# Closing part of a decoder layer: sigmoids, squares and the last norm's products dealt out anew over three engines

### Which function is being tuned?

```python
x = x + jnp.dot(jnp.concatenate([a, b], axis=-1), w_out[i])
x = x + hier_moe(rms_norm(x, g_ffn[i]), ...)          # 32 experts, all weights read
gate = jax.nn.sigmoid(jnp.dot(rms_norm(x, g_ple[i]), w_ple_gate[i]))
x = x + jnp.dot(p[i], w_ple_proj[i]) * gate
return rms_norm(x, g_final)                           # x / sqrt(mean(x*x) + eps) * g_final
```

### What was edited?

ScalarE takes the last two sigmoids one after the other, loads the root's table, and only then squares the third piece. The squares of the last two pieces go to VectorE (`tensor_tensor_reduce`), which also adds up the partial sums. GpSimd multiplies the first three pieces by `g_final`, each as soon as its x is ready, in place of one. ScalarE scales those three halves by the reciprocal; VectorE makes only the last half of the output in one step.

```diff
--- before.py
+++ after.py
@@ -227,6 +227,7 @@
         w_in_first = sem("w_in_first_half")
         gain_ps, gain_ready = sem("gain_ps"), sem("gain_ready")
         x_added, copied_act = sem("x_added"), sem("copied_act")
+        summed_up = sem("final_squares_summed_up")
         slice_ps, slice_act, slice_added, x_sliced = map(sem, ("slice_ps", "slice_act", "slice_added", "x_sliced"))
         main_s = {n: sem("m_" + n) for n in names}
         more_s = {n: sem("o_" + n) for n in names}
@@ -403,7 +404,7 @@
             for t in range(TILES):
                 for half in range(2):
 
-                    sp.wait_ge(*((final_out_act, 1) if (t, half) == (1, 0) else (final_out, min(2 * t + half + 1, 3))))
+                    sp.wait_ge(*((final_out, 1) if (t, half) == (1, 1) else (final_out_act, 2 * t + half + 1)))
                     sp.dma_start(out_dram[t][:, 512 * half:512 * half + 512], half_of(h_sb, t, half)
                                  ).then_inc(out_done, 16)
             sp.wait_ge(out_done, 16 * 2 * TILES)
@@ -607,21 +608,38 @@
             def square_piece(n):
 
                 t, lo, hi, bank = PIECES[n]
-                square(3, t, n - 2 * t, x_sb[:, t, lo:hi], final_x, n + 1)
+                act.wait_ge(final_x, n + 1)
+                act.wait_ge(squared, 6 + TILES * SLICES + n)
+                act.activation(scratch[:, 0:hi - lo], x_sb[:, t, lo:hi], ACT.Square,
+                               accum_out=sum_sq[:, 10 + n:11 + n]).then_inc(squared, 1)
+
+            def root_of_final(t):
+
+                act.wait_ge(summed_up, t + 1)
+                act.activation(root[:, 6 + t:7 + t], sum_sq[:, 8 + t:9 + t], ACT.Sqrt, scale=1.0 / D, bias=eps[:, 0:1]
+                               ).then_inc(rooted, 1)
+
+            def scale_out(t, half):
+
+                act.wait_ge(inverted, 7 + t)
+                act.wait_ge(gained, 2 * t + half + 1)
+                act.activation(half_of(h_sb, t, half), half_of(h_sb, t, half), ACT.Copy, scale=rstd[:, 6 + t:7 + t]
+                               ).then_inc(final_out_act, 1)
 
             open_piece(0)
-            for n in range(1, len(PIECES)):
-                open_piece(n)
-                if n == len(PIECES) - 1:
-                    load_table(ACT.Sqrt)
-                square_piece(n - 1)
-            square_piece(len(PIECES) - 1)
-            for t in range(TILES):
-                root_of(3, t)
-            act.wait_ge(gained, 1)
-            act.wait_ge(inverted, 8)
-            act.activation(half_of(h_sb, 1, 0), half_of(h_sb, 1, 0), ACT.Copy, scale=rstd[:, 7:8]
-                           ).then_inc(final_out_act, 1)
+            open_piece(1)
+            square_piece(0)
+            open_piece(2)
+            square_piece(1)
+            open_piece(3)
+            open_piece(4)
+            load_table(ACT.Sqrt)
+            square_piece(2)
+            root_of_final(0)
+            scale_out(0, 0)
+            scale_out(0, 1)
+            root_of_final(1)
+            scale_out(1, 0)
 
 
         @block.gpsimd
@@ -678,8 +696,9 @@
             pool.dma_start(g_final_row, a["g_final"].rearrange("(o n) -> o n", o=1)).then_inc(gain_row_in, 16)
 
             pool.wait_ge(gain_ready, 1)
-            pool.wait_ge(final_x, 3)
-            pool.tensor_tensor(half_of(h_sb, 1, 0), half_of(x_sb, 1, 0), g_final[:, 0:512], ALU.mult).then_inc(gained, 1)
+            for n, (t, lo, hi, _) in enumerate(PIECES[0:3]):
+                pool.wait_ge(final_x, n + 1)
+                pool.tensor_tensor(h_sb[:, t, lo:hi], x_sb[:, t, lo:hi], g_final[:, lo:hi], ALU.mult).then_inc(gained, 1)
 
 
         @block.vector
@@ -953,20 +972,18 @@
                 dve.wait_ge(opened, n + 1)
                 done(dve.tensor_tensor(gate, gate, ple[t][:, lo:hi], ALU.mult))
                 dve.tensor_tensor(x_part, x_part, gate, ALU.add).then_inc(final_x, 1)
-                if n == 2:
-                    base_of(3, 0)
-            base_of(3, 1)
-            dve.wait_ge(squared, squares(3, 1) + 2)
-            dve.wait_ge(based, 7)
-            column = sum_column(3, 1, 1)
-            dve.scalar_tensor_tensor(out=base[:, 7:8], in0=sum_sq[:, column:column + 1], scalar=1.0 / D,
-                                     in1=base[:, 7:8], op0=ALU.mult, op1=ALU.add).then_inc(based, 1)
-            for t in range(TILES):
-                scale = invert(3, t)
-                for half in range(t, 2):
-                    dve.scalar_tensor_tensor(out=half_of(h_sb, t, half), in0=half_of(x_sb, t, half), scalar=scale,
-                                             in1=g_final[:, 512 * half:512 * half + 512], op0=ALU.mult,
-                                             op1=ALU.mult).then_inc(final_out, 1)
+                if n > 2:
+                    dve.wait_ge(final_x, n + 1)
+                    done(dve.tensor_tensor_reduce(gate, x_part, x_part, 1.0, 0.0, ALU.mult, ALU.add,
+                                                  sum_sq[:, 10 + n:11 + n]))
+                if n == 3:
+                    dve.wait_ge(squared, 6 + TILES * SLICES + 2)
+                    dve.tensor_reduce(sum_sq[:, 8:9], sum_sq[:, 10:12], AX, ALU.add).then_inc(summed_up, 1)
+            invert(3, 0)
+            dve.wait_ge(squared, 6 + TILES * SLICES + 3)
+            dve.tensor_reduce(sum_sq[:, 9:10], sum_sq[:, 12:15], AX, ALU.add).then_inc(summed_up, 1)
+            dve.scalar_tensor_tensor(out=half_of(h_sb, 1, 1), in0=half_of(x_sb, 1, 1), scalar=invert(3, 1),
+                                     in1=g_final[:, 512:1024], op0=ALU.mult, op1=ALU.mult).then_inc(final_out, 1)
 
 
         @block.tensor
```

### What did one profiled run look like?

One profiled execution on the slowest core, in us unless ns is written; L12 is line 12 of the kernel. 1 busy time (PEld: TensorE's weight loads), 2 busy tenths in 40 slices (PEclk: granted clock), 3 DMA queues, 4 the chain that ended last, 5 costly groups with the idle time before them and its releaser, 6 DMA issues.

```text
span 596.9 us, 6305 instructions
## 1 busy us (share of the span) xinstructions
PE 443.2 (74%) x2664; PEld 216.2 (36%) x2664; DVE 68.8 (12%) x193; ACT 83.6 (14%) x212; POOL 22.4 (4%) x40
## 2 busy tenths in 40 slices
PE   8999999999867566656575646674676566957993
PEld 7887555552322123213221312141123221513561
DVE  2002221440100010001000000000000000200006
ACT  5002133531010001000100010000000100102135
POOL 0107102000000000000000000000000000000000
PEclk9999999999998688867877888688877986999998
DMA  8997968659999999999999999999999999999901
GB/s 340 394 325 281 388 246 298 232 179 410 424 422 430 426 429 427 425 431 426 429 427 426 430 426 430 427 428 430 426 430 423 426 429 426 412 395 373 364 31 70
DMA packets 36921, 223.75 MB, mean 375 GB/s; under 512 B 4920, under 2 KB 13792, under 8 KB 26528
## 3 DMA queue, kind: packets, MB, share of 16 engines
q1 hardware_dynamic: 35328, 217.87, 88.9%
q0 software_dynamic: 1568, 5.52, 2.6%
HBM read 222.32 MB, written 1.06 MB: 374 GB/s over the span
## 4 chain that ended last, share of the span: by engine, by line
PE 48%; DMA 42%; DVE 2%; SPq 2%; issue 2%; ACT 2%; DVEq 0%; ACTq 0%
DMA ring<-in_w_down 20%; PE psum L1259 14%; DMA ring<-in_w_up 12%; DMA ring<-in_w_gate 9%; PE psum L1018 7%; PE psum L1239 5%; PE psum L1062 4%; PE psum L1438 4%; PE psum L1212 3%; PE psum L1022 2%; PE psum L1339 2%; SPq L360 1%; PE psum L1161 1%; PE psum L1406 1%; DMA x_sb<-in_x 1%
## 5 line engine op out<-in xcount | busy, mean ns | idle before, releaser
L1259 PE MATMUL psum<-ring,bias_area 128*32 128x512 f32 x1088 | 155.8, 729 | 111.4 <-DMA ring<-in_w_down 50.5
L1259 PEld LDWEIGHTS psum<-ring,bias_area 128*32 128x32 f32 x1088 | 40.5, 129 | 202.9 <-issue 200.5
L1018 PE MATMUL psum<-hT,ring 128*128 128x256 f32 x192 | 42.0, 380 | 0.8 <-ACT hT L450 0.8
L1212 PEld LDWEIGHTS psum<-pool_area,h_sb 128*128 128x128 f32 x256 | 32.6, 205 | 18.0 <-issue 18.0
L1018 PEld LDWEIGHTS psum<-hT,ring 128*128 128x128 f32 x192 | 36.3, 190 | 6.3 <-ACT hT L450 1.0
L1212 PE MATMUL psum<-pool_area,h_sb 128*128 128x128 f32 x256 | 34.5, 292 | 3.8 <-issue 3.8
L1339 PE MATMUL psum<-qk_area,pool_area 128*128 128x512 f32 x56 | 25.7, 601 | 6.3 <-DVE qk_area L897 6.3
L1438 PE MATMUL psum<-ring,bias_area 128*128 128x512 f32 (+1 forms) x80 | 29.5, 512 | 1.0 <-ACT bias_area L587 1.0
L1062 PE MATMUL psum<-ring,hT 128*128 128x512 f32 x64 | 29.6, 598 | 0.0
L1239 PE MATMUL psum<-ring,bias_area 128*32 128x512 f32 x208 | 24.1, 595 | 1.5 <-DVE bias_area L715 0.9
L450 ACT ACTIVATE bias_area<-psum,gains 128x128 f32<-128x128 f32 x32 | 9.2, 368 | 102.1 <-PE psum L1212 102.1
(11 more groups left out here) (194 smaller groups left out, 329.3 us busy)
## 6 DMA issues: line engine op xcount, KB each, us to landing
ring<-in_w_down SPq DMA_DIRECT2D x32, 2048.0 KB, 16.8
ring<-in_w_gate SPq DMA_DIRECT2D x31, 2048.0 KB, 19.3
ring<-in_w_up SPq DMA_DIRECT2D x30, 2048.0 KB, 18.5
ring<-in_w_in SPq DMA_DIRECT2D x3, 2048.0 KB, 17.5
ring<-in_w_out SPq DMA_DIRECT2D x2, 2048.0 KB, 10.7
ring<-in_w_ple_gate SPq DMA_DIRECT2D x4, 1024.0 KB, 16.6
ring<-in_w_in SPq DMA_DIRECT2D x2, 1024.0 KB, 7.4
x_sb<-in_x SPq DMA_DIRECT2D x2, 512.0 KB, 3.6
```

What stands on the lines that cost most here:

```text
L1018: return pe.matmul(psum[:, chunk_bank[m], half:half + SEQ], w[c // 2][:, c % 2, P * m:P * m + P], hT[:, c, :], start=(c == 0 and m % 2 == ...
L1212: last = pe.matmul(psum[:, 6 + half, P * (c % 4):P * (c % 4) + P], eighths(h_sb, t, c), select[:, t, :, :], start=(t == 0), stop=(t == 1))
L1259: last = pe.matmul(psum[SLOTS * e:SLOTS * e + SLOTS, bank, :], lhsT[:, SLOTS * e:SLOTS * e + SLOTS], slots[e][:, lo:lo + 512], start=start ...
```

### How long did it take before?

| | before |
|---|---|
| median of 3 runs | 599.43 us (598.91 to 600.58) |
| profiled execution, its own time | 598.75 us |
| its span in the profile | 596.9 us |
| TensorE busy | 443.2 us (74%) |
| VectorE busy | 68.8 us (12%) |
| ScalarE busy | 83.6 us (14%) |
| GpSimd busy | 22.4 us (4%) |
| last arithmetic instruction ends | 593.75 us |

### What did the forecast say?

The prediction took the closing part's chain over ScalarE and VectorE as the bound: its end at about 593.2 us without stalls, 595.35 with them, 1.6 us later than 593.75. It forecast 600.9 us, range 599.5 to 602.1.

### Did it help?

Change in run time: +0.42%.

The kernel after the change takes 602.3 us in the median of 13 runs (600.41 to 605.18), the kernel before 600.18 us in 13 runs beside them (598.84 to 602.65). The ratio is 1.0042 with a 95% interval of 1.0025 to 1.0059: slower, by 1.5 to 3.5 us.

What follows compares the result with a forecast made beforehand.

Steps and rivals of the forecast that it cites:

- The main cause of the slow-down: Closing part: GpSimd's products and VectorE's additions exclude each other; three such products, each costing about 0.95 us.
- That GpSimd gets its turn in the gap behind a multiplication: Closing part: each GpSimd product goes in between VectorE's multiplication and its addition, costing about 0.95 us.
- That the old stall was free: Closing part before the change: the stall of 0.95 us on VectorE's 256-column addition hid behind the table load.
- What the rest of the change gains: Closing part without stalls: the last scaling ends at about 593.2 us, 0.5 us earlier than before.
- The sum over the closing part: End of the closing part: last scaling at 595.35 us, stated as 593.75 + 1.6 us, stores behind unchanged.
- the first reciprocal stand behind the last piece's square: Closing part, VectorE: last square ends near 592.5 us, first reciprocal follows at 592.7, two scalings at 594.2.
- the base and the scatter put on it: Whole kernel: 599.43 us from three runs as starting time; forecast 600.9 us, range 599.5 to 602.1.

### Why was the prediction wrong, and where it held?

The forecast was 600.9 us, with a range up to 602.1, and a slow-down of over 0.3% was given 0.35 against 0.61 for no change beyond 0.3%. Measured were 602.3 us, 0.2 us above the range, and a ratio of 1.0042. "The closing part" is the stretch from the start of the first sigmoid behind the experts to the end of the last arithmetic instruction.

**The main cause of the slow-down was named and holds.** While GpSimd multiplies x by `g_final`, VectorE's addition of two operands in SBUF stands still, and each such meeting costs VectorE 0.95 us. The change makes three of them out of one, on the chain that sets the end. With the products taken out of the new kernel its closing part fell from 13.15 to 10.62 us, and its time to 600.15 us, no slower than the old one's 600.49 beside it; with two unused products put into the old kernel it rose from 11.52 to 13.11 us, and the time by 0.44% (0.21 to 0.67). The Trainium skill, SBUF — State Buffer, section "Who interferes with whom", says that a VectorE instruction with two SBUF inputs contends with a GpSimd instruction that reads SBUF, because VectorE's second input comes over the read interface that both share. This case's traces agree: additions of 0.69 us took 1.65, beside ScalarE instructions that kept their 0.63 us for a square of 512 columns. A pair of rows from the pooling mixer of the old kernel agrees too. There a VectorE instruction with one operand in PSUM and one in SBUF was issued in the middle of a GpSimd sum and took the 0.42 us that it takes with GpSimd idle (at 71.84 us):

```profile
57.62 0.73 POOL L656 TENSOR_TENSOR pool_area<-pool_area 128x256 f32<-128x256 f32 x1
...
57.91 0.42 DVE L754 CUSTOM_DVE_ANT_0 attn_area<-psum,bias_area 128x256 f32<-128x256 f32 x1
```

No run moved an operand of the stalled additions themselves.

**That GpSimd gets its turn in the gap behind a multiplication: held.** The forecast had each product slip in between a VectorE multiplication and the addition behind it. Each product is released while VectorE is in a multiplication; it waits for that one to end, goes next, and the addition waits for it. All three times the product ended 1.13 or 1.14 us after the multiplication, and the addition 0.54 or 0.55 us later, or 0.28 with half the columns.

**That the old stall was free: held, by the timeline.** Before the change one addition already took 1.37 us in place of 0.42. It ended at 589.20 us, and the square that needed it could not start before 589.83, as ScalarE was loading a table until 589.81. The last addition, put off with it, ended at 589.98, and its square had to wait for ScalarE until 590.52. The old kernel without its one product was not run.

**What the rest of the change gains: under-counted.** With all three products taken out, the closing part is 0.90 us shorter than before. This is what the rest of the change (sigmoid and table load ahead of a square, two squares on VectorE, three scalings on ScalarE) gains without stalls. I had counted 0.5 us.

**The sum over the closing part: held, in part by luck.** The last arithmetic was to end 1.6 us later; measured from the first sigmoid on it ends 13.15 - 11.52 = 1.63 us later. But two terms of it were off and cancelled: the gain without stalls was 0.90 us, not 0.5, and the three stalls cost 2.53 us (13.15 - 10.62), not the 2.15 that the forecast's own two ends, 593.2 us without stalls and 595.35 with them, leave for them. Along the way the stalled additions were to end at 586.7, 588.9 and 590.5 us and ended at 586.82, 589.09 and 590.83, so the third was 0.33 us late; the last scaling was to end at 595.35 and ended at 595.44. Of each such lateness 0.09 us is the later start of the closing part. The stores behind take 3.13 us to the end of the span, against 3.15 before. The forecast also had the first reciprocal stand behind the last piece's square; with the reciprocal moved ahead of the last addition the closing part took 12.30 us, so this order costs 0.85 us beside the stalls.

**The step that failed is the base and the scatter put on it.** The forecast stood on 599.43 us, the median of three runs. Thirteen runs gave 600.18 us, 29 runs 600.49, so the base was 0.75 to 1.06 us low, and 0.75 of the 1.4 us that I missed by are that. The rest, 0.65 us, is the difference of the medians, 2.1 us, against the 1.5 us that the forecast added to its base (its own sum said 1.6). The closing part doesn't hold that rest: it was 1.63 us longer. The fastest run of each differs from the other's by 1.57 us (600.41 against 598.84).

What lies ahead of the closing part scatters by more than the change is worth. In the five profiled executions the first sigmoid started at 582.23, 582.32, 584.07, 585.29 and 587.34 us, over code that no edit touched. The later it started, the lower TensorE's granted clock had been from 540 to 579 us.

| profiled execution | granted clock, 540 to 579 us | first sigmoid | closing part | against before |
|---|---|---|---|---|
| before | 1.00 | 582.23 us | 11.52 us | |
| after | 0.99 | 582.32 us | 13.15 us | +1.63 us |
| after, products left out | 0.90 | 585.29 us | 10.62 us | -0.90 us |
| before, two products added | 0.93 | 584.07 us | 13.11 us | +1.59 us |
| after, first reciprocal ahead | 0.87 | 587.34 us | 12.30 us | +0.78 us |

So whether the median's surplus over 1.63 us is scatter or a small effect of its own stays open: the interval, 1.5 to 3.5 us, includes 1.63. The old kernel with two products added shows such a surplus too, 2.7 us in the medians against 1.59 in the closing part. And with a sum of 1.6 us against a bound of 1.8 us (0.3% of 600), 0.61 for "within 0.3%" leaned on a margin of 0.2 us that the base and the scatter could not carry; the chances of the two outcomes should have been near even, and the range should have gone 1 us higher.

### What carries over to other kernels?

Before an elementwise product goes to GpSimd, look at what VectorE does in that moment: if its operations read two SBUF operands, as here, the product costs VectorE almost its whole length (0.95 us for 512 columns), while GpSimd's busy share of 4% still looks like room. A stall that is free because another engine is loading a table or waiting is no measure of what the second and third will cost. Where a change acts in the last 12 us of 600, compare that stretch in the traces, from a fixed event to the end, and take the base from many runs: here three runs were 0.75 us off, while the stretch agreed with the sum to 0.03 us, two errors of 0.4 us in it having cancelled.

### What did the runs show of the hardware that had not been expected?

- The same instructions ahead of the closing part ran up to 5.1 us apart (first sigmoid at 582.23 and 587.34 us). Nearly all of it arises between 541 and 558 us: ScalarE made the same copy at 541.50 and 541.30 us, and a later one at 552.92 and 558.04. A table of stretches shows the granted clock there; the columns are the stretch, its length, the busy time and instructions of TensorE, its weight loads, VectorE, ScalarE and GpSimd, then the granted clock, the transfers' share and GB/s. First before, with the earliest first sigmoid, and three groups of its matmuls:

```profile
540.00:579.00 39.00, 34.90 (x222) 19.96 (x223) 3.44 (x5) 9.41 (x27) 0.00 (x0) 1.00 0.77 268
545.00:550.00 5.00, 3.10 (x11) 1.83 (x12) 0.69 (x1) 1.74 (x6) 0.00 (x0) 1.00 1.09 372
```

```profile
542.51 1.93 PE L1406 MATMUL psum<-ring,bias_area 128*32 128x256 f32 x32 [1.05 <-DMA ring<-in_w_down]
544.92 1.13 PE L1417 MATMUL psum<-qk_area,pool_area 128*128 128x256 f32 x4 [0.48 <-ACT qk_area L584]
...
548.70 1.96 PE L1438 MATMUL psum<-ring,bias_area 128*128 128x512 f32 x4 [1.02 <-ACT bias_area L587]
```

  and the kernel after with the first reciprocal moved, with the latest:

```profile
540.00:579.00 39.00, 33.66 (x204) 17.76 (x203) 2.62 (x4) 8.78 (x25) 0.00 (x0) 0.87 0.79 275
545.00:550.00 5.00, 4.38 (x28) 2.07 (x20) 0.00 (x1) 0.37 (x1) 0.00 (x0) 0.54 1.09 368
```

```profile
543.77 3.64 PE L1424 MATMUL psum<-ring,bias_area 128*32 128x256 f32 x32 [2.50 <-DMA ring<-in_w_down]
547.89 1.98 PE L1435 MATMUL psum<-qk_area,pool_area 128*128 128x256 f32 x4 [0.48 <-ACT qk_area L585]
...
552.51 3.23 PE L1456 MATMUL psum<-ring,bias_area 128*128 128x512 f32 x4 [1.02 <-ACT bias_area L588]
```

  From 350 to 540 us the two read alike, 0.82 and 423 GB/s. Then TensorE waited 2.50 us for a weight transfer in place of 1.05 and began the first group 1.26 us later; from 545 to 550 us its granted clock was 0.54 in place of 1.00, mostly the lower of its two levels, 1.2 GHz, in place of 2.4, and the same three groups took 3.64, 1.98 and 3.23 us in place of 1.93, 1.13 and 1.96. That is 3.8 us more, and with the 1.26 it makes up the 5.1. Why the transfer came later, and whether the longer wait is what brought the clock down, was not tried.
- A product of 512 columns on GpSimd shows 1.36 to 1.65 us where it meets VectorE, and 1.04 us for a product or sum of that size alone: its row includes the wait for VectorE. The Trainium skill, GPSIMD Engine Reference, section "Elementwise — side-by-side cycle accounting", gives about 2.6 cycles per element for a two-input operation. At the 1.2 GHz that the page states, that is an estimate of 1.11 us for 512 elements. It is close to the 1.04 us of the trace and to the 1.13 us between the multiplication's end and the product's.
- VectorE's fused square and sum took 0.42 us for 256 columns and its read-out 0.08 us, while ScalarE's read-out after a square of that size took 0.19 us.
